# More expert pairs with seven products, and two of their four weight sums made by an accumulating transfer

### Which function is being tuned?

```python
def chunk(xi):
    ...
    u = jnp.take(expert_down, idx, axis=0)
    act = jax.nn.gelu(jnp.einsum('btd,bthkd->bthk', xi, u).astype(jnp.float32))
    v_sel = jnp.take(expert_up, idx, axis=0)
    return jnp.einsum('bthk,bthkd->btd', (g * act).astype(xi.dtype), v_sel)
```

### What does the change do?

`SEVEN` gets 19 pairs, from pair 12 on two in five. Of a pair's four weight sums VectorE computes two as before (`seven_weights3`, `seven_weights2`); for the other two ScalarE writes the negated term (`seven_minus`) and GpSimd issues a transfer that adds the weights' second halves from HBM (`accum_op=ALU.add`). The four products with weight sums follow with chunk 2p + 7 in place of 2p + 4, in another order of banks, the sums get two homes in turn, and the parts of the activations get more buffers, each wait being worked out from the last user of the buffer.

```diff
-        SEVEN = tuple(range(7, 56, 3))
+        SEVEN = (7, 12, 15, 17, 20, 22, 25, 27, 30, 32, 35, 37, 40, 42, 45, 47, 50, 52, 55)
...
+        V_STEPS = (("weights3", -2, 1), ("weights2", -2, 1), ("rows", -3, 4), ("rows_low", -1, 1),
+                   ("low_second", 5, 1), ("low_first", 6, 1))
+        A_STEPS = (("minus_first", -2, 1), ("minus_second", -1, 1), ("rows_high", -2, 1), ("high_second", 4, 1),
+                   ("high_first", 5, 1))
+        SUMS_AT = 7
...
             if i - NW in IN_SEVEN:
                 l, m, j = IN_SEVEN[i - NW]
-                s.wait_ge(seven_v, seven_count(l, m, ("weights2", "weights4")[j]))
+                s.wait_ge(seven_v, seven_v_at(l, m, "weights2"))
+                if j == 0:
+                    s.wait_ge(seven_a, seven_a_at(l, m, "minus_first"))
...
-        SUM_T = ar(0, 4, 512)
+        SUM_HOMES = (ar(0, 4, 512), 4), (ar(5120, 4, 512), 14)
...
+        S_HOMES = x2_home(6), split_home(4), split_home(14)
+        A_HOMES = ([GH, GL_], 0), x2_home(2), x2_home(4), split_home(18), x2_home(0), split_home(16)
...
-                t.wait_ge(seven_v, seven_count(l, m, "weights_low0"))
-                for n, (bank, part) in enumerate(((1, 1), (2, 3), (3, 2), (6, None))):
-                    if n == 2:
-                        t.wait_ge(seven_v, seven_count(l, m, "weights_low1"))
+                t.wait_ge(seven_v, seven_v_at(l, m, "low_second"))
+                for n, bank, part in ((2, 2, 3), (3, 3, 2), (0, 1, 1), (1, 6, None)):
+                    if n == 0:
+                        t.wait_ge(seven_v, seven_v_at(l, m, "low_first"))
...
-                if c % 2 == 0 and c // 2 - 2 in SEVEN:
-                    seven_sums(c // 2 - 2)
+                if c % 2 and (c - SUMS_AT) // 2 in SEVEN:
+                    seven_sums((c - SUMS_AT) // 2)
...
+        def seven_minus(a, l, c):
+            for m, p in enumerate(SEVEN):
+                w = sum_t(m)
+                if c == 2 * p + AT["minus_first"]:
...
+                    a.activation(w[:, 0, :], raw[:, i % NW, 0:512], ACT.Copy, scale=-1.0).then_inc(seven_a, 1)
+                if c == 2 * p + AT["minus_second"]:
+                    a.wait_ge(seven_v, seven_v_at(l, m, "weights2"))
+                    a.activation(w[:, 1, :], w[:, 3, :], ACT.Copy, scale=-1.0).then_inc(seven_a, 1)
...
-                v.tensor_tensor(SUM_T[:, 0:2, :], raw[:, i % NW:i % NW + 2, 512:1024],
-                                first.rearrange("p (a b) -> p a b", a=2), ALU.subtract).then_inc(seven_v, 1)
-            else:
-                v.wait_ge(seven_v, seven_count(l, m, "weights13"))
-                v.tensor_tensor(SUM_T[:, 2, :], SUM_T[:, 1, :], first[:, 0:512], ALU.add).then_inc(seven_v, 1)
-                v.wait_ge(seven_v, seven_count(l, m, "weights2"))
-                v.tensor_tensor(SUM_T[:, 3, :], second[:, 0:512], SUM_T[:, 2, :], ALU.subtract).then_inc(seven_v, 1)
...
+        def seven_weights3(v, l, m):
...
+            v.tensor_tensor(sum_t(m)[:, 2, :], raw[:, (i + 1) % NW, 512:1024], raw[:, i % NW, 512:1024],
+                            ALU.subtract).then_inc(seven_v, 1)
+
+        def seven_weights2(v, l, m):
...
+            v.tensor_tensor(w[:, 3, :], w[:, 2, :], raw[:, i % NW, 0:512], ALU.add).then_inc(seven_v, 1)
...
+                if c - 146 in [2 * p for p in SEVEN]:
+                    m, p = SEVEN.index((c - 146) // 2), (c - 146) // 2
+                    g.wait_ge(seven_a, seven_a_at(l, m, "minus_second"))
+                    g.wait_ge(early_sum, 16 * (N_SUMS * l + 3 + m))
+                    rows = bass.AP(d[f"l{l}_up"].tensor, 2 * p * 131072 + 512, [[1024, 128], [131072 - 512, 2], [1, 512]])
+                    g.dma_start(sum_t(m)[:, 0:2, :], rows, accum_op=ALU.add).then_inc(early_sum, 16)
```

More of the change, by code:

```diff
@@ L93, in build @@
         IOT2 = sb("IOT2", [128, 128, 2], BF16)[:, :, :]
-        with nc.sbuf_tensor("split_t", [128, 10, 512], F32R) as SPLIT:
+        with nc.sbuf_tensor("split_t", [128, 20, 512], F32R) as SPLIT:
             pass
@@ L153, in build, with seven_v_at, seven_a_at @@
         seven_v, seven_a, seven_done = (sem("seven_" + n) for n in ("sums_low", "high", "products"))
[L155 to L162, removed]
+        V_STEPS = (("weights3", -2, 1), ("weights2", -2, 1), ("rows", -3, 4), ("rows_low", -1, 1),
+                   ("low_second", 5, 1), ("low_first", 6, 1))
+        A_STEPS = (("minus_first", -2, 1), ("minus_second", -1, 1), ("rows_high", -2, 1), ("high_second", 4, 1),
+                   ("high_first", 5, 1))
+        AT = {what: at for what, at, _ in V_STEPS + A_STEPS}
+        SUMS_AT = 7
+        V_COUNT, A_COUNT = [{} for _ in SEVEN], [{} for _ in SEVEN]
+        n_v = n_a = 0
+        for c in range(124):
+            for what, at, n in V_STEPS:
+                for m, p in enumerate(SEVEN):
+                    if c == 2 * p + at:
+                        n_v += n
+                        V_COUNT[m][what] = n_v
+            for what, at, n in A_STEPS:
+                for m, p in enumerate(SEVEN):
+                    if c == 2 * p + at:
+                        n_a += n
+                        A_COUNT[m][what] = n_a
+        N_V, N_A, N_SUMS = n_v, n_a + 1, 3 + len(SEVEN)
+        def seven_v_at(l, m, what):
+            return N_V * l + V_COUNT[m][what]
+        def seven_a_at(l, m, what):
+            return N_A * l + A_COUNT[m][what]
         def width(i):
@@ L1059, in build, with x2_home, split_home, before @@
         LOW_T = SPLIT[:, 6:10, :]
+        SUM_HOMES = (ar(0, 4, 512), 4), (ar(5120, 4, 512), 14)
+        def x2_home(k):
+            return [X2[:, k + w, :, :].rearrange("p w t -> p (w t)") for w in range(2)], 0
+        def split_home(k):
+            return [SPLIT[:, k + w, :] for w in range(2)], k + 2
+        S_HOMES = x2_home(6), split_home(4), split_home(14)
+        A_HOMES = ([GH, GL_], 0), x2_home(2), x2_home(4), split_home(18), x2_home(0), split_home(16)
+        OF_SUM_T, OF_S, OF_A = [], [], []
+        for m in range(len(SEVEN)):
+            OF_SUM_T.append(max(m - 1, 0) % 2)
+            OF_S.append(m % 2 if SEVEN[m] < 20 else (m + 1) % 3)
+        for p in range(64):
+            if p in SEVEN:
+                homes = (2, 4, 5) if p >= 20 else (2, 4)
+            elif p > SEVEN[-1]:
+                homes = ((0, 3, 1)[(63 - p) % 3],)
+            else:
+                homes = (0, 1, 2) if p < SEVEN[0] else (0, 1, 3) if p >= 21 else (0, 1)
+            OF_A.append(min(homes, key=lambda h: max((q for q in range(p) if OF_A[q] == h), default=-1)))
+        assert OF_A[63] == 0
+        def before(of, n):
+            return max((q for q in range(n) if of[q] == of[n]), default=None)
+        def sum_t(m):
+            return SUM_HOMES[OF_SUM_T[m]][0]
         def split_s(p):
-            if SEVEN.index(p) % 2:
-                return [SPLIT[:, 4 + w, :] for w in range(2)]
-            return [X2[:, 6 + w, :, :].rearrange("p w t -> p (w t)") for w in range(2)]
+            return S_HOMES[OF_S[SEVEN.index(p)]][0]
         def parts_g(p):
[L1067 to L1071, removed]
+            return A_HOMES[OF_A[p]][0]
         def bases(l):
@@ L1227, in seven_own @@
                     three(t, PS[:, 4, :], a_, [w[:, 0:512] for w in (hw, lw)], False, False)
-                    t.wait_ge(seven_v, seven_count(l, m, "rows_low"))
+                    t.wait_ge(seven_v, seven_v_at(l, m, "rows_low"))
                     a_ = [w[:, 0:128] for w in split_s(p)]
@@ L1243, in seven_sums @@
                     e = three(t, PS[:, bank, :], a_, [w[:, n, :] for w in (HIGH_T, LOW_T)],
-                              n < 3 and m == 0, n < 3 and m == len(SEVEN) - 1)
+                              bank < 4 and m == 0, bank < 4 and m == len(SEVEN) - 1)
                 e.then_inc(seven_done, 1)
@@ L1307, in gelus_early @@
         def gelus_early(a, l, lo, hi, n):
-            a.wait_ge(early_sum, 16 * (3 * l + n))
+            a.wait_ge(early_sum, 16 * (N_SUMS * l + n))
             a.activation(G[:, lo:hi, :], G[:, lo:hi, :], ACT.Gelu_apprx_tanh).then_inc(act_tail, 1)
@@ L1340, in split_g_scalar @@
                 a.wait_ge(act_head, N_HEAD * l + N_HEAD)
-            if p in (1, 2):
+            q = before(OF_A, p)
+            if q is None:
                 a.wait_ge(w_used, up)
[L1343 to L1348, removed]
+                a.wait_ge(g_low, 64 * l + A_HOMES[OF_A[p]][1])
+            elif q in SEVEN:
+                a.wait_ge(seven_done, len(SEVEN) * l + SEVEN.index(q) + 1)
+            else:
+                a.wait_ge(w_used, up + 2 * q + 2)
             if HEADS[2 * p + 1]:
@@ L1351, in split_g_scalar @@
             a.activation(gh, G[:, 2 * p:2 * p + 2, :].rearrange("p e t -> p (e t)"), ACT.Copy).then_inc(g_high, 1)
+        def seven_minus(a, l, c):
+            for m, p in enumerate(SEVEN):
+                w = sum_t(m)
+                if c == 2 * p + AT["minus_first"]:
+                    i, q = bases(l)[2] + 2 * p, before(OF_SUM_T, m)
```

(102 more changed lines are left out.)

### What did one profiled run look like?

The page is one execution under the profiler, slowest core; times in us unless marked ns, Lnnn a source line. Parts: engine busy times, 40 slices in busy tenths (PEclk is TensorE's granted clock), DMA queues, the critical chain, the costliest instruction groups (busy, mean ns, idle before and its releaser), DMA issues.

```text
span 2052.6 us, 31641 instructions
## 1 busy us (share of the span) xinstructions
PE 2033.5 (99%) x11770; PEld 1748.5 (85%) x11770; DVE 1644.6 (80%) x2959; ACT 1360.1 (66%) x2309; POOL 373.2 (18%) x183
## 2 busy tenths in 40 slices
PE   8999999999999999999999999999999999999998
PEld 7788988888888888887888888888888888888888
DVE  7968988889879999877589888899699999733456
ACT  6664688878756666566646888787566666544674
POOL 1447800000000000012379100000000000045341
PEclk9999999999999999999999999999999999999999
DMA  6445855555566566664357655555556656666454
GB/s 232 154 155 166 237 174 173 170 170 167 173 195 204 187 211 207 205 206 147 125 167 220 193 173 166 174 171 168 184 198 210 200 193 206 214 220 196 128 156 138
DMA packets 108461, 376.26 MB, mean 183 GB/s; under 512 B 12372, under 2 KB 17908, under 8 KB 107412
## 3 DMA queue, kind: packets, MB, share of 16 engines
q1 hardware_dynamic: 107444, 369.00, 56.9%
q0 software_dynamic: 864, 5.24, 1.3%
HBM read 367.87 MB, written 1.08 MB: 180 GB/s over the span
## 4 chain that ended last, share of the span: by engine, by line
PE 95%; DVE 3%; ACT 1%; issue 0%; DMA 0%; POOL 0%; SPq 0%; DVEq 0%; ACTq 0%
PE ps L211 29%; PE ps L205 15%; PE ps L212 15%; PE ps L207 15%; PE ps L206 15%; PE ps L1120 3%; PE ps L1099 1%; DVE arena L813 1%; DVE WL L192 1%; PE ps L1143 0%; DVE arena L810 0%; PE ps L2388 0%; PE ps L2412 0%; PE ps L1146 0%; PE ps L1847 0%
## 5 line engine op out<-in xcount | busy, mean ns | idle before, releaser
L186 ACT ACTIVATE WH<-raw 128x1024 fp32r<-128x1024 f32 (+1 forms) x680 | 700.2, 1035 | 293.7 <-PE ps L207 192.5
L211 PE MATMUL ps<-X,WH 128*128 128x512 f32 x2528 | 893.1, 396 | 0.1
L212 PE MATMUL ps<-X,WL 128*128 128x256 f32 x2528 | 707.6, 280 | 0.0
L192 DVE TENSOR_TENSOR WL<-raw,WH 128x1024 fp32r<-128x1024 f32 (+1 forms) x554 | 659.8, 1193 | 51.7 <-ACT WH L186 51.3
L198 POOL TENSOR_TENSOR WL<-raw,WH 128x1024 fp32r<-128x1024 f32 x126 | 319.0, 2556 | 1563.5 <-ACT WH L186 1561.4
L211 PEld LDWEIGHTS ps<-X,WH 128*128 128x128 f32 x2528 | 473.5, 187 | 104.8 <-issue 0.6
L212 PEld LDWEIGHTS ps<-X,WL 128*128 128x128 f32 x2528 | 477.6, 189 | 0.1
L205 PE MATMUL ps<-WH,X 128*128 128x512 f32 (+1 forms) x774 | 305.9, 395 | 1.5 <-DVE X L414 0.9
L207 PE MATMUL ps<-WH,X 128*128 128x512 f32 (+1 forms) x774 | 301.4, 389 | 0.0
L206 PE MATMUL ps<-WL,X 128*128 128x512 f32 (+1 forms) x774 | 301.3, 389 | 0.0
L205 PEld LDWEIGHTS ps<-WH,X 128*128 128x128 f32 x774 | 145.7, 188 | 34.2 <-issue 2.1
(11 more groups left out here) (354 smaller groups left out, 2630.5 us busy)
## 6 DMA issues: line engine op xcount, KB each, us to landing
raw<-in_l_down_dram SPq DMA_DIRECT2D x256, 512.0 KB, 3.6
raw<-in_l_up_dram SPq DMA_DIRECT2D x256, 512.0 KB, 4.2
raw<-in_l_wq_dram SPq DMA_DIRECT2D x32, 512.0 KB, 3.5
raw<-in_w_qk_dram SPq DMA_DIRECT2D x24, 512.0 KB, 4.2
raw<-in_w_gates_dram SPq DMA_DIRECT2D x24, 512.0 KB, 3.5
raw<-in_l_nat_dram SPq DMA_DIRECT2D x16, 512.0 KB, 3.3
raw<-in_l_wout_dram SPq DMA_DIRECT2D x16, 512.0 KB, 3.5
raw<-in_l_win_dram SPq DMA_DIRECT2D x16, 512.0 KB, 3.8
```

The lines of the kernel that those rows point to most:

```text
L186: a.activation(WH[:, i % NW, 0:w], raw[:, i % NW, 0:w], ACT.Copy).then_inc(w_high, 1)
L192: v.tensor_tensor(WL[:, i % NW, 0:w], raw[:, i % NW, 0:w], WH[:, i % NW, 0:w], ALU.subtract).then_inc(w_low_v, 1)
L211: t.matmul(PS[:, bank, :], w[0], X2[:, k, :, :].rearrange("p w t -> p (w t)"), start=first, stop=False)
L212: return t.matmul(PS[:, bank, 0:256], w[1], X2[:, k, 0, :], start=False, stop=last)
```

### What were the times without the change?

| | |
|---|---|
| time, median of 3 runs | 2057.95 us (2053.0 to 2062.04) |
| profiled execution | 2054.43 us, span 2052.6 us |
| TensorE busy | 2033.5 us, 99% |
| VectorE busy | 1644.6 us, 80% |
| ScalarE busy | 1360.1 us, 66% |
| GpSimd busy | 373.2 us, 18% |
| DMA | 376.26 MB, mean 183 GB/s |

### Did it help?

Change in run time: +0.43%.

The changed kernel takes 2066.24 us (median of 7 runs, 2064.22 to 2069.76) against 2057.35 us for the kernel before on the same chips: a ratio of 1.0043, 95% interval 1.0029 to 1.0056, or 8.9 us more.

What follows compares the result with a forecast made beforehand. TensorE was taken to bound the up stage of both expert layers; 4 x 3 x 0.225 = 2.7 us of saved matmuls, all else hidden, gave 2055.5 us, 8 in 10 between 2051 and 2061.5.

Steps and rivals of the forecast that it cites:

- within 0.5%: Whole kernel: outcome of a time within 0.5% of the kernel before, chance 0.89; faster by over 0.5% got 0.03.
- TensorE bounds the up stage; twelve saved matmuls are worth 2.7 us: Up stages of both expert layers: four more seven-product pairs, 21 matmuls for 24 each, 0.225 us per matmul, save 2.7 us.
- VectorE has 10 us less to do per layer and stays near nine tenths busy: Up stage: 20 us of weight sums per layer go, two new pairs bring back about 5 us each.
- DMA share from 0.60 to near 0.8: Up stages: accumulating transfers add 20 MB, about 100 us of all engines over two stages.
- Weight loads landed in 4.2 us and may take longer, with some slack: Up stage weight loads: may land later than 4.2 us, with some slack; no delay to TensorE counted.
- A transfer lands well ahead of its use: Up stage: a 1024 KB transfer landed in 9.6 us; six chunks, about 15 us, lie between issue and first use.
- The strongest way to slower: slow loads or a dense VectorE, 0.4 us for each of 38 pairs, 2070 us: Up stages: slowed loads or VectorE's denser stretches make TensorE wait; about 2070 us; slower by over 0.5% got chance 0.08.

Runs made afterwards that it cites:

- thin transfers: Changed kernel with each accumulating transfer moving 16 of its 128 partitions, every operation and wait kept: 2063.23 us, ratio to before 1.0022.

### Why was the prediction wrong?

The forecast was 2055.5 us, no real change, between 2051 and 2061.5. Measured: 2066.24 us against 2057.35, 0.4% slower. The change of 0.43% is still among the outcomes "within 0.5%" that got a chance of 0.89, but no real change was forecast, the loss of 8.9 us is clear of its interval, and the time lies 4.7 us above the range.

**Main cause.** The 38 accumulating transfers that make two of the four weight sums share the DMA engines with the weight loads. The engines' share rose from 0.60 to 0.62 before to about 0.82 in the middle of the first up stage, ScalarE's wait for loads from 7 to 55 us in one up stage, and TensorE lost 7.7 us in the middle of the two up stages to low parts that VectorE delivered late. With the transfers cut to an eighth of their bytes, and every operation of every engine kept, that loss fell to 1.7 us, ScalarE waited 4.4 us for loads, and the kernel took 2063.23 us against 2058.85 before on the same chip, 0.22% slower in place of 0.43%.

**Second cause.** 3.9 us were lost where the two up stages begin. The split of the first pair's activations now waits for the last matmul of the first product, though its own buffer is free. Removing that wait alone removed both gaps, but the ratio won only about 1 us, less than its interval, as TensorE then lost 9.6 us in the middle in place of 7.7. Removing it together with seven eighths of the transfers' bytes brought the kernel to 1.0002 of the time before (0.9993 to 1.0012), and the 2.7 us of saved matmuls were then used up by the waits that were left: 1.7 us in the middle and 1.5 at the ends of the two stages.

**Third, read from the trace alone.** The final addition of the extra banks comes two chunks later and stands before the last chunks' low parts on VectorE, and TensorE waits there for 1.4 us in both layers together. No run tried the old place.

Point by point:

- *TensorE bounds the up stage; twelve saved matmuls are worth 2.7 us.* Right. Twelve fewer were recorded (11758 for 11770), and TensorE's waits in the two up stages (13.0 us, 0.6 before) less these 2.7 us give +9.7 us, where the two stages became 10.1 us longer.
- *VectorE has 10 us less to do per layer and stays near nine tenths busy.* Right: 20 us less in all, 180 of 200 us busy in the middle. With thin transfers it was as busy (183 of 200 us) and TensorE hardly waited: it was not short of time, it got its work late and in a bunch.
- *DMA share from 0.60 to near 0.8.* Right: 0.80 to 0.83, with 118 us of all engines (5.7% of 2068 us) where about 100 were worked out.
- *"Weight loads landed in 4.2 us and may take longer, with some slack."* This is the step that failed. No size was put on the slack. It put at nothing what turned out to be 7.7 us. The median landing rose only to 4.6 us, but 74 of the 256 loads took more than 5.5 us, the longest 8.0, against 7 and 6.6 before, and the first profile had already shown ScalarE waiting for loads now and then (7.0 us). The mean share hid that a transfer of 512 KB took time worth 3.1 us of all 16 engines (118 / 38), and that the loads under way with it took 5.2 us on average where the others took 4.0.
- *A transfer lands well ahead of its use.* Right: 8.6 us, and neither TensorE's nor ScalarE's waits name such a transfer. The cost lay with its neighbours in the queue.
- *The strongest way to slower: slow loads or a dense VectorE, 0.4 us for each of 38 pairs, 2070 us.* The first half of it is what happened, at 0.2 us per pair (7.7 / 38). The path was named, but being slower by over 0.5% got a chance of 0.08, and the waits at the start and the end were missed: both stand in the diff, as a wait that now covers the first pair, and as steps moved from 8 to 10 chunks behind the last pair.

The Trainium skill says, in "DMA: Bandwidth & Descriptors", section "Queues, rings and completion order", that each DMA engine takes turns between the queues that have work. The trace fits that: the loads' own queue moved the same 369 MB as before, and its landing times followed the other queue's load (4.2 us before, 4.6 with the full transfers, 4.1 with thin ones).

### What carries over to other kernels?

A transfer that replaces vector work is not free because its own result comes in time: ask what it does to the loads that feed the bottleneck, and size it by the engines' time, not by its bytes. A stage in which TensorE is fully busy can still have helpers with little slack; look at the rows in which the rounding engine already waits for loads, and at what else stands behind that wait in the same in-order queue. When waits are generated by a rule, compare the first and the last item of each stage by hand: here the rule that was safe for all was too strict for the first pair.

### What was not expected of the hardware?

- An accumulating transfer of 512 KB from HBM into SBUF took 3.1 us of all 16 DMA engines (5.7% of 2068 us, over 38), and 272 packets ((11200 - 864) / 38). Without the accumulation it took 1.7 us (3.1% of 2064.7 us, over 38) and 144 packets. A weight load of the same size took 1.6 us (55.4% of 2068 us for 369 MB). The packets show where the time goes: an accumulating transfer came as 256 packets of 2 KB with a median of 178 ns, the plain one as 128 of 4 KB with 159 ns, the time that a 4 KB packet of a load took as well. Half the bytes took about the same time. No run had 2 KB packets without accumulation, so which of the two costs the time stays open.
- The first product, with no instruction changed, is either about 390.8 or about 393.3 us long, layer by layer, at the same granted clock. The 512-column matmuls of it average 395 ns in one case and 399 in the other. What decides it stays open.
